# Experts of a routed feed-forward layer: scale and shift of the gathered rows on ScalarE in place of VectorE

### Which function is being tuned?

```python
u = x * (1.0 + sc_f) + sh_f
...
def moe_ffn(u, w_router, w13, w2):
    Bsz, S, D = u.shape
    t = u.reshape(-1, D)
    logits = (t @ w_router).astype(jnp.float32)
    top_val, top_idx = lax.top_k(logits, TOP_K)
    top_w = jax.nn.softmax(top_val, axis=-1)
    out = jnp.zeros_like(t)
    for e in range(N_EXPERTS):
        gate_e = jnp.sum(jnp.where(top_idx == e, top_w, 0.0), axis=-1).astype(t.dtype)
        out = out + gate_e[:, None] * swiglu_2(t, w13[e], w2[e])
    return out.reshape(Bsz, S, D)
```

### What was edited?

Scale and shift move to ScalarE.

`gathered_dve` is gone. Its eight instructions an expert are made by ScalarE, as activations with the function Identity, a scale and a bias for each row, in `gathered_act` ahead of the cast. ScalarE now waits for `gathered` (for `first_gathered` in the first part of expert 0), makes four columns, waits for its own `xu_ready`, casts, and does so again for the second part. What was read from PSUM by VectorE is read from there by ScalarE; the memory used, the other signals and the places of the casts and of L3401 stay. The lines of the changed kernel are L3385 (the activations), L3389 (the cast) and L3395 (the subtraction).

```diff
-            if i in (UP_HALVES + 2, UP_HALVES + 3) and tiles == 1 and not r.last:
-                gathered_dve(dve, r.e + 1, (i - UP_HALVES - 2,))
             if i in (UP_HALVES + 5, UP_HALVES + 6) and tiles == 1 and not r.last:
                 gathered_lower_dve(dve, r.e + 1, (i - UP_HALVES - 5,))
...
-    def gathered_dve(dve, e, parts=(0, 1), ready=None):
-
-        dve.wait_ge(*((gathered, e + 1) if ready is None else ready))
+    def gathered_act(act, e, parts=(0, 1), first=False):
         for part in parts:
+            act.wait_ge(*((first_gathered, 1) if first and part == 0 else (gathered, e + 1)))
             for k in range(4 * part, 4 * part + 4):
-                ins = dve.tensor_scalar(xu[:, k, :], bank(6 + k // 4)[:, (k % 4) * P:(k % 4 + 1) * P],
-                                        mod_col[:, 1, 4, k:k + 1], mod_col[:, 1, 3, k:k + 1], ALU.mult, ALU.add)
+                ins = act.activation(xu[:, k, :], bank(6 + k // 4)[:, (k % 4) * P:(k % 4 + 1) * P], ACT.Identity,
+                                     scale=mod_col[:, 1, 4, k:k + 1], bias=mod_col[:, 1, 3, k:k + 1])
             ins.then_inc(xu_ready, 1)
-
-    def gathered_act(act, e, parts=(0, 1)):
-        for part in parts:
             act.wait_ge(xu_ready, 2 * e + part + 1)
             act.copy(xg[:, 4 * part:4 * part + 4, :], xu[:, 4 * part:4 * part + 4, :]).then_inc(xgh_ready, 1)
...
-                    gathered_act(act, 0)
+                    gathered_act(act, 0, first=True)
...
                     for part in range(2):
-                        gathered_dve(dve, 0, (part,), (first_gathered, 1) if part == 0 else None)
                         gathered_lower_dve(dve, 0, (part,))
```

### Where does the old version spend its time?

How to read it: one execution, slowest core, us unless ns; L and a number is a source line. 1 busy time by engine, 2 the same in 40 slices (tenths; PEclk the granted TensorE clock), 3 DMA queues, 4 the chain that set the end, 5 groups by cost and what they waited for, 6 DMA issues and landing times.

```text
span 2407.9 us, 32886 instructions
## 1 busy us (share of the span) xinstructions
PE 2345.6 (97%) x12955; PEld 1945.0 (81%) x12955; DVE 1788.5 (74%) x1999; ACT 1288.8 (54%) x1365; POOL 163.2 (7%) x193
## 2 busy tenths in 40 slices
PE   9999999999999999999999998899999999999997
PEld 7888878888888878879977887668888888888875
DVE  5873377867763468769586558868988889889988
ACT  4432344434432443444554346737777778777774
POOL 0000000001000000000010003500000000000010
PEclk9999999999999999999999998899999999999998
DMA  9767158757756167654234553239999999999995
GB/s 362 259 243 192 56 161 282 274 200 277 268 219 173 49 226 260 260 205 154 106 128 163 203 188 115 72 148 328 381 374 377 389 356 384 381 380 377 376 378 193
DMA packets 306339, 596.83 MB, mean 248 GB/s; under 512 B 61735, under 2 KB 97325, under 8 KB 306093
## 3 DMA queue, kind: packets, MB, share of 16 engines
q1 hardware_dynamic: 286002, 521.09, 60.1%
q0 software_dynamic: 19792, 73.95, 8.4%
q10 hardware_dynamic: 428, 0.15, 0.0%
HBM read 589.36 MB, written 5.78 MB: 247 GB/s over the span
## 4 chain that ended last, share of the span: by engine, by line
PE 91%; DVE 5%; ACT 2%; issue 1%; DMA 1%; POOL 0%; ACTq 0%; DVEq 0%; SPq 0%
PE psum L976 19%; PE psum L977 19%; PE psum L1009 13%; PE psum L1126 6%; PE psum L1542 3%; PE psum L1025 3%; PE psum L1549 2%; PE psum L1143 2%; PE psum L3183 2%; PE psum L969 1%; PE psum L971 1%; PE psum L970 1%; PE psum L2274 1%; PE psum L2275 1%; PE psum L2277 1%; DVE ring_r L1224 1%
## 5 line engine op out<-in xcount | busy, mean ns | idle before, releaser
L1224 DVE TENSOR_TENSOR ring_r<-ring,ring_r 128x2048 fp32r<-128x2048 f32 x286 | 651.6, 2287 | 184.5 <-ACT ring_r L1218 184.3
L1218 ACT CAST ring_r<-ring 128x2048 fp32r<-128x2048 f32 x286 | 546.4, 1912 | 388.8 <-PE psum L1009 207.5
L1224 DVE TENSOR_TENSOR ring_r<-ring,tail_r 128x2048 fp32r<-128x2048 f32 x143 | 327.2, 2288 | 100.5 <-ACT tail_r L1218 100.2
L1218 ACT CAST tail_r<-ring 128x2048 fp32r<-128x2048 f32 x143 | 273.3, 1911 | 148.7 <-PE psum L1126 69.7
L976 PE MATMUL psum<-ring_r,arena_r 128*128 128x512 f32 (+1 forms) x872 | 335.1, 387 | 2.4 <-DVE arena_r L1311 1.9
L977 PE MATMUL psum<-ring_r,arena_r 128*128 128x512 f32 (+1 forms) x872 | 331.0, 382 | 0.0
L976 PE MATMUL psum<-ring_r,xT_r 128*128 128x512 f32 (+1 forms) x576 | 215.6, 380 | 2.6 <-ACT ring_r L1218 2.6
L977 PE MATMUL psum<-ring_r,z_r 128*128 128x512 f32 (+1 forms) x576 | 213.5, 376 | 0.0
L1009 PE MATMUL psum<-ring_r,z_r 128*128 128x512 f32 (+1 forms) x864 | 194.8, 369 | 0.0
L976 PEld LDWEIGHTS psum<-ring_r,arena_r 128*128 128x128 f32 x872 | 164.1, 188 | 34.8 <-DVE arena_r L1311 2.3
L977 PEld LDWEIGHTS psum<-ring_r,arena_r 128*128 128x128 f32 x872 | 164.3, 188 | 30.4
(11 more groups left out here) (576 smaller groups left out, 3794.5 us busy)
## 6 DMA issues: line engine op xcount, KB each, us to landing
ring<-in_moe_w SPq DMA_DIRECT2D x264, 1024.0 KB, 7.0
arena<-in_ada_w POOLq DMA_DIRECT2D x48, 1024.0 KB, 8.8
ring<-in_ffn_wg SPq DMA_DIRECT2D x44, 1024.0 KB, 7.0
ring<-in_ffn_wu SPq DMA_DIRECT2D x44, 1024.0 KB, 6.8
ring<-in_ffn_wd SPq DMA_DIRECT2D x44, 1024.0 KB, 6.9
ring<-in_ffn_w SPq DMA_DIRECT2D x33, 1024.0 KB, 5.4
ring<-in_mlstm_w_in SPq DMA_DIRECT2D x8, 2048.0 KB, 7.6
ring<-in_s_w_glu SPq DMA_DIRECT2D x4, 2048.0 KB, 10.9
```

The source lines that it names most:

```text
L1218: act.copy(upper[i % UPPERS], place(PN[r.key, i])).then_inc(upper_ready, 1)
L1224: dve.tensor_tensor(low, raw, upper[i % UPPERS], ALU.subtract).then_inc(lower_ready, 1)
```

### How long did it take before?

| what | us |
|---|---|
| runs | 2405.34, 2407.14, 2407.38; median 2407.14 |
| span of the profiled execution | 2407.9 |
| TensorE busy | 2345.6 (97%) |
| VectorE busy | 1788.5 (74%) |
| ScalarE busy | 1288.8 (54%) |
| expert layer, from the first L3388 to the end | 1621.65 to 2407.9 |

### What was expected?

TensorE was taken to set the pace, its start on D10 fixed by ScalarE's cast of D7. Loop +6.5, expert 0 -0.3 and no table term gave +6.2 us, so 2413.3 us, range 2407.0 to 2416.5.

### Did it help?

New time over old: 1.0024, so close to no change.

| | before | after |
|---|---|---|
| median of 20 runs each, us | 2407.9 | 2414.76 |
| ratio of the runs, 95% interval | | 1.0024, 1.0016 to 1.0032 |
| span of the profiled execution, us | 2407.9 | 2413.1 |
| one pass of the expert loop, us | 94.32 | 95.24 |

The forecast was 2413.3 us in a range of 2407.0 to 2416.5, a sum of +6.2 us. The single runs of one kernel spread widely (before 2404.8 to 2415.8), so I read the result from **the pass**: the time from the first L969 of one expert (the first matmul of D10) to that of the next, which in the passes without a late load repeats to 0.05 us within either of the two profiles.

What follows compares the result with a forecast made beforehand.

Steps and rivals of the forecast that it cites:

- No slack at L969: At D10's first matmul TensorE waits for VectorE's low part; any delay of that part delays TensorE, 0.93 us a pass.
- The start of D7's cast decides, VectorE's row behind it is rigid: ScalarE's cast of D7 sets when TensorE can begin D10, 12.04 us later; VectorE works 10.09 us between without a gap.
- 7.76 us from D5's cast to D7's: On ScalarE in the loop, D7's cast starts 7.76 us after D5's, formerly 6.83: 0.93 later, +6.5 us over seven passes.
- rival C: Slower by more: ScalarE's own signal costs 0.3 us or more, or register work shows; +10, about 2416 to 2419; chance 0.10.
- A weight load's wait of 1.28: The weight load's idle time at L969 grows from 0.35 to near 1.28 us, seven times.
- Expert 0, -0.3: Preparation ahead of the loop: start later by 0.14, two TensorE waits totalling 0.41 removed, so -0.3 us.
- Function tables: ScalarE's instruction order holds as many table loads as before; the activations bring none, so no term.
- Rival A: TensorE hardly notices: activations take 1.0 us a group or the lag is given back elsewhere; 2405.5 to 2408.5, chance 0.25.
- Rival B: Faster, as VectorE was the bound: waits at L969, a late stretch and expert 0 gain, to 2403.0 us; chance 0.05.
- The upper edge of the forecast, 2415.3: Top of the main forecast, 2411.7 to 2415.3 us, for a lag of 0.7 to 1.15 us a pass; chance 0.60.

Runs made afterwards that it cites:

- subs_early: Changed kernel with VectorE's two subtractions moved from behind the low parts of D7 and D8 to behind D5 and D6; 2410.06 us, 0.9999 of the kernel before.
- spread: Changed kernel with ScalarE's first group (four activations and small cast) one step earlier, behind D4's high part; 2408.96 us, 0.9996 of the kernel before.
- dve_keeps: Changed kernel with VectorE also doing eight scale-and-shift instructions a pass into a place nobody reads; 2415.91 us, 1.0025 of the kernel before.
- one_wide: Changed kernel with one 128x512 activation in place of four in each group, rows scaled wrongly; 2407.25 us, 0.9993 of the kernel before.
- spread_subs: Changed kernel with ScalarE's first group a step earlier and VectorE's two subtractions behind D5 and D6; 2407.4 us, 0.9994 of the kernel before.
- six_acts: Changed kernel with six activations in place of four in each group, the extra two writing where nobody reads; 2425.81 us, 1.0080 of the kernel before.
- opening_only: Kernel before with scale and shift moved to ScalarE for expert 0 alone, the loop as before; 2407.56 us, 0.9993 of the kernel before.
- before_subs_early: Kernel before, VectorE still doing scale and shift, with its two subtractions moved forward behind D5 and D6; 2404.45 us, 0.9991 of the kernel before.
- loop_only: Kernel before with scale and shift moved to ScalarE in the expert loop alone, expert 0 as before; 2416.83 us, 1.0033 of the kernel before.

### Why was the prediction right, step by step?

- **No slack at L969** (the waiting weight load of the earlier trace rows): right. The lag of 0.91 at D7's cast became 0.92 of a pass.
- **The start of D7's cast decides, VectorE's row behind it is rigid**: right, and shown from both ends. subs_early shortens the row and leaves the cast late; spread moves the cast back and leaves the row; either brings the pass back.
- **7.76 us from D5's cast to D7's**: measured 7.74. A group of four took 1.50 us, L683's price; the wait for ScalarE's own signal cost 0.03 (1893.92 + 1.50 = 1895.42, cast at 1895.45), 0.04 in the sum. The register work ahead of the cast stayed hidden, so rival C has nothing to stand on.
- **A weight load's wait of 1.28**: measured 1.26, seven times, 8.8 us.
- **Expert 0, -0.3**: measured -0.45. The mis-sized term is the gain behind the second part: I counted the two waits that ScalarE's lateness caused (0.41), and the stretch to the L976 at 1648.25 shrank by 0.59. Of this, 0.39 lies between the first L992 and the L976 that waited for ScalarE (5.97 us before, 1623.72 to 1629.69; 5.58 after, 1624.95 to 1630.53), where the row showed an idle time of 0.20 only. Idle time is less than a wait costs here: the matmul behind it was longer too, 0.50 us against 0.39. The measured -0.45 stands at the edge of the range that I had given this term.
- **Function tables**: none added; the activations stand between casts with no load ahead of them.
- **Rival A** (given back elsewhere): both executions have a pass with late loads, but the slower TensorE did not have fewer: 98.24 in one pass after, 95.70 before. Its other leg, activations at 1.0 us a group, fell at 1.50.
- **Rival B** (VectorE was the bound): fell with dve_keeps and one_wide. Its ceiling, what the waits at L969 could give, was real: 0.25 us a pass. I had put its condition at a group under 0.8 us; by my own sum it is 0.86. one_wide, with 0.77, meets it, and shows how little lies behind it.
- **The time**: 2413.3 forecast, 2414.76 measured. Half of the difference is the starting point, the median of three runs (2407.14), where 20 runs gave 2407.9. That leaves 6.9 us between the medians and 5.8 by the ratio (3.9 to 7.7), against 5.99 by the passes and expert 0, and 6.2 forecast; a closer agreement than these intervals would be luck. The upper edge of the forecast, 2415.3, left out the -0.3 of expert 0; with it, it is 2414.9.

The Trainium skill's figure for ScalarE from PSUM ("VectorE: DVE Perf Modes", section on the TRN2 errata), an estimate of 0.25 us for 128 elements, would have called the change neutral; the pitch was 0.35 us, and the measurement decides. The estimate of 0.41 us by "ScalarE: Activation LUTs", rules for kernel authors, lies between that pitch and the 0.45 us that the profile gives as the mean duration of one; four in a row cost by the pitch.

### What carries over to other kernels?

Where the engine that sets the pace waits for one low part or one tile at a known place, follow the row behind it back to the last gap: only the event at that gap counts, and work taken off an engine upstream of another wait turns into idle time. Work moved to an engine with idle time left (ScalarE was busy for 72 of 93 us) still costs if it lands in front of the one instruction that others wait for; here the same eight instructions cost 0.92 us a pass or nothing, depending on whether they stood one step or two apart. Before work is moved between engines, ask if changing the order alone does it: here it gave all of the 0.25 us a pass that there was to gain.

### What I had not expected

**TensorE's clock goes with most of the scatter, outside of the change.** In the stretch from 1500 to 1550 us, ahead of the experts, and again around the routing, the granted clock is below 1.00 and differs between executions. Windows (clock third from the end) of spread_subs, whose span was 2412.0 although its passes were among the shortest:

```profile
1500.00:1550.00 50.00, 42.86 (x673) 32.60 (x672) 42.93 (x101) 40.87 (x120) 39.98 (x42) 0.78 0.06 16
```

In the kernel before the mean there was 0.86, and around the routing (1600 to 1620, 1620 to 1640) 0.92 and 1.00, against 0.76 and 0.81 in spread_subs. A mean between 1.2 and 2.4 GHz is a mix of the two levels. spread_subs reached its first L969 at 1725.13, the kernel before at 1716.95 and spread at 1715.21, with the same work ahead: 10 us of scatter, more than the whole effect. The other executions bear it out: dve_keeps has 0.78 and 0.79 (1500 to 1550, 1600 to 1640) and its first L969 at 1725.34; the remaining nine have 0.86 and 0.91 to 0.96, and theirs between 1715.21 and 1721.58. Of the 29 runs of the kernel before beside six_acts, the nine with a mean granted clock of 0.981 or less took 2411.16 to 2416.28 us, the other twenty 2403.89 to 2411.09.

**The clock in the last expert differs between the two profiles, and I can't say why.** In the last expert of both profiled executions TensorE waits about 1.9 and 2.2 us for late parts. Before, the mean clock of the ten us in which the first wait lies or ends (2334.26 to 2344.26) was 0.83, and again 0.83 from 2384.26 to 2394.26; after, the answering windows had 1.00 and 0.96 with waits of 1.98 and 2.22. That goes with the 3.38 us by which the end of the profiled execution was shorter after. The lower clock came with the waits in one execution and hardly in the other, so that the waits brought it down is not shown.

**Late loads lengthen other passes each time**: one by 1.4 us before, one by 3.0 after, none in opening_only, spread, six_acts and before_subs_early, two by under 1 us in loop_only, one in spread_subs, three each in one_wide and dve_keeps. I found no tie to the change and did not test one.
